# Expert rows kept in one of six buffers, weights put in per slot, and a thirteenth expert slot

## The diff under test

- Gather and scatter of a pair use the same one of six buffers. The result is put into it as `share * x1 + (down product)`; share is ALPHA at the rows of a token's first choice and 0 at those of its second.
- The choice weight multiplies the hidden rows, with a weight for each slot, made by ten more matmuls of the slot table.
- At the end the two rows are only added; x1 is not loaded again, and its four scaled matmul pairs are gone.
- A thirteenth slot holds expert weights, in space that the first layer norm's parameters and part of the arena had; the second layer norm's parameters are loaded after pair 11.
- Both halves of the last pair's rows are written by VectorE (before, ScalarE copied one). VectorE's loop over pairs is written out.

```diff
@@ -47,7 +47,8 @@
 NE, NG, EPG = 32, 4, 8
 CAP = 64
 PAIRS = NE // 2
-SLOTS = 12
+SLOTS = 13
+ROWS_IN = 6
 OVT = (2 * T) // CAP + 1
 OVP = (OVT + 1) // 2
 COLS = PAIRS + OVP
...
@@ -201,6 +202,12 @@
             at = RING + (s + 5) % 8 * EW
             return arena[:, at:at + EW]
 
+        def gate_up_of(s):
+            return expert(s)[:, 0:2 * D] if s < 12 else arena[:, EW:RING]
+
+        def down_of(s):
+            return expert(s)[:, 2 * D:EW] if s < 12 else scratch[:, 0:D]
+
         xa_hi, xa_lo = under(0, [("xa_hi", [P, KD, T]), ("xa_lo", [P, KD, T])])
         oh_lo, oh_hi = under(0, [("slot_in_pair", [P, 2 * TT, P]), ("pair_of_slot", [P, 2 * TT, EVEN])])
         eq_hi, = under(2048, [("in_pair", [P, 2 * TT, EVEN])])
...
@@ -220,15 +227,13 @@
         kv_s = tile3(XT, 4, 1024)
         rst = arena[:, XT + 4096:XT + 4352].rearrange("p (u v) -> p u v", u=2)
         xgT = work[:, 2048:4096].rearrange("p (u k t) -> p u k t", u=2, k=KD)
-        yo = work[:, 4352:6400].rearrange("p (u n) -> p u n", u=2)
         sg = work[:, 6400:6656].rearrange("p (u n) -> p u n", u=2)
         hid = work[:, 6656:6912].rearrange("p (u n) -> p u n", u=2)
         hidT = work[:, 6912:7168].rearrange("p (u n) -> p u n", u=2)
         picked = arena[:, RING:RING + 8 * D].rearrange("p (t g n) -> p t g n", t=4, g=2)
-        dg = work[:, 8192:8704].rearrange("p (g t n) -> p g t n", g=2, t=4)
 
         w_ring = sb("w_ring", [P, 4, D])
-        xg = [work[:, 7168:8192], w_ring[:, 3, :], work[:, 0:1024], work[:, 1024:2048]]
+        xg = [work[:, 7168:8192], w_ring[:, 3, :], work[:, 0:1024], work[:, 1024:2048], work[:, 4352:5376], work[:, 5376:6400]]
         w_hi2, w_lo2 = under(CO["cmask"][0], [("w_hi2", [P, D]), ("w_lo2", [P, D])])
         assert CO["cmask"][0] + 2 * D <= CO["sdecay"][0]
         cst = sb("cst", [P, NCONST])
...
@@ -256,9 +261,10 @@
         pt_n = tile3(spare + 512, 3, P)
         oTs = tile3(spare + 896, 4, NS)
         lg_s = sb("lg_s", [P, NS + PAST])
-        scaled_id = lg_s[:, 0:P]
-        stack_s = lg_s[0:3 * NS, P:P + NS]
-        wcol = lg_s[:, 2 * P:2 * P + 2 * TT + 1]
+        stack_s = lg_s[0:2 * NS, P:P + NS]
+        wsl, csl = (lg_s[:, at:at + COLS] for at in (P + NS, P + NS + COLS))
+        wsl_o, csl_o = (lg_s[:, at:at + 1] for at in (P + NS + 2 * COLS, P + NS + 2 * COLS + 1))
+        eq_w = work[:, 2560:2560 + 2 * TT * EVEN].rearrange("p (n e) -> p n e", n=2 * TT)
 
         gng = arena[:, 2048:2048 + G]
         stage = scratch[:, 0:1088].rearrange("p (u t) -> p u t", u=2)
...
@@ -267,6 +273,7 @@
         x1T = w_ring[:, 3, :].rearrange("p (k t) -> p k t", k=KD)
         ln_g = scratch[:, 0:1024]
         ln_b = scratch[:, 1024:2048]
+        ln2g, ln2b = w_ring[:, 0, :], w_ring[:, 1, :]
         rtr = work[:, 4096:6400]
         logs = work[:, 6700:6700 + TT * 36].rearrange("p (t n) -> p t n", t=TT)
 
...
@@ -661,8 +666,8 @@
             GU = 2 * D
 
             def load_parts(s, rows):
-                sp.dma_start(expert(s)[:, 0:GU], rows[:, 0:GU]).then_inc(s_e[s], 16)
-                sp.dma_start(expert(s)[:, GU:EW], rows[:, GU:EW]).then_inc(s_ed[s], 16)
+                sp.dma_start(gate_up_of(s), rows[:, 0:GU]).then_inc(s_e[s], 16)
+                sp.dma_start(down_of(s), rows[:, GU:EW]).then_inc(s_ed[s], 16)
 
             for s in range(3):
                 load_parts(s, experts_d[s])
@@ -680,8 +685,10 @@
             for s in range(3, 8):
                 load_parts(s, experts_d[s])
             sp.wait_ge(s_x1, TT)
-            sp.dma_start(ln_g, ln2_g.partition_broadcast(P)).then_inc(s_ln2, 16)
-            sp.dma_start(ln_b, ln2_b.partition_broadcast(P)).then_inc(s_ln2, 16)
+            sp.wait_ge(s_x1s, 16 * (TT - 1))
+            sp.wait_ge(s_ln1, 48)
+            sp.wait_ge(s_x1t, TT + 1)
+            load_parts(12, experts_d[12])
 
 
             def next_experts(n):
...
@@ -690,17 +697,18 @@
             def refill_down(n):
                 sp.wait_ge(s_dn, n + 1)
                 for e in next_experts(n):
-                    sp.dma_start(expert(e % SLOTS)[:, GU:EW], experts_d[e][:, GU:EW]).then_inc(s_ed[e % SLOTS], 16)
-
-            for n in range(11):
+                    sp.dma_start(down_of(e % SLOTS), experts_d[e][:, GU:EW]).then_inc(s_ed[e % SLOTS], 16)
+
+            for n in range(10):
                 sp.wait_ge(s_gu, n + 2)
                 for e in next_experts(n):
-                    sp.dma_start(expert(e % SLOTS)[:, 0:GU], experts_d[e][:, 0:GU]).then_inc(s_e[e % SLOTS], 16)
+                    sp.dma_start(gate_up_of(e % SLOTS), experts_d[e][:, 0:GU]).then_inc(s_e[e % SLOTS], 16)
                 if n > 0:
                     refill_down(n - 1)
-            refill_down(10)
+            refill_down(9)
             sp.wait_ge(s_dn, 12)
-            sp.dma_start(x_tm[:, 0:3], x1_d[0:3 * P].rearrange("(t p) n -> p t n", p=P)).then_inc(s_x, 16)
+            sp.dma_start(ln2g, ln2_g.partition_broadcast(P)).then_inc(s_ln2, 16)
+            sp.dma_start(ln2b, ln2_b.partition_broadcast(P)).then_inc(s_ln2, 16)
 
             sp.wait_ge(s_nov, 1)
             nov = sp.value_load(ev_i[0:1, 2 * OVP:2 * OVP + 1], min_val=0, max_val=OVP)
...
@@ -1151,14 +1159,6 @@
             mm(rank_of[:, 1:TT], before, sel[:, 1:TT], start=False, stop=True, skip_group_check=True
                ).then_inc(s_pre, 1)
 
-            pe.wait_ge(s_wt, 1)
-            for g in range(2):
-                for c in range(2):
-                    mm(ps[c * CAP:(c + 1) * CAP, 5, g * TT:(g + 1) * TT], ident[:, g * CAP:(g + 1) * CAP], wts[:, c, :],
-                       start=True, stop=True, skip_group_check=True)
-            mm(ps[NS:2 * NS, 5, 2 * TT:2 * TT + 1], ident[:, 0:NS], wts[:, 0, TT - 1:TT], start=True, stop=True,
-               skip_group_check=True).then_inc(s_wc, 1)
-
             stay_active(17)
             for n in range(2 * TT):
                 if n % TT == 0:
@@ -1169,15 +1169,20 @@
                 r = P if n < 2 * TT - 1 else NS
                 m = mm(ps[:, 4, 0:EVEN], oh_lo[0:r, n], eq_hi[0:r, n], start=n == TT, stop=n == 2 * TT - 1)
             m.then_inc(s_ohu, 1)
-            stay_active(21)
-
-
-            def turn_tokens(n, u, par, bank=0):
-                pe.wait_ge(s_gx[u], par)
+            pe.wait_ge(s_wt, 1)
+            for n in range(2 * TT):
+                r = P if n % TT < TT - 1 else NS
+                m = mm(ps[:, 5, 0:EVEN], oh_lo[0:r, n].bitcast(F32), eq_w[0:r, n], start=n == 0, stop=n == 2 * TT - 1)
+            m.then_inc(s_ohu, 1)
+            stay_active(14)
+
+
+            def turn_tokens(n, bank=0):
+                pe.wait_ge(s_gx[n % 4], 16 * (n // 4 + 1))
                 if bank == 0:
                     pe.wait_ge(s_xc, n)
                 for k in range(KD):
-                    m = tr(ps[:, bank + k // 4, (k % 4) * P:(k % 4 + 1) * P], xg[u][:, k * P:(k + 1) * P], P)
+                    m = tr(ps[:, bank + k // 4, (k % 4) * P:(k % 4 + 1) * P], xg[n % ROWS_IN][:, k * P:(k + 1) * P], P)
                 m.then_inc(s_xt, 1)
 
             def gate_up(slots, u, loaded):
...
@@ -1239,31 +1244,21 @@
                     down(PAIRS + i, (0, 1), 0, loaded=False)
 
             pe.wait_ge(s_dg, 1)
-            pe.wait_ge(s_yl, 1)
             pe.wait_ge(s_ye, PAIRS + nov + 2)
-            pe.wait_ge(s_x, 48)
-            def scaled_x1(t):
-                for half in range(2):
-                    mm(ps[:, 2 * t + half, :], scaled_id, x_tm[:, t, half * 512:(half + 1) * 512], start=True, stop=True,
-                       skip_group_check=True)
-
-            for t in range(3):
-                scaled_x1(t)
-            for _ in range(8):
+            for _ in range(28):
                 mm(ps[:, 7, 0:P], ident, ident, start=True, stop=True)
             for t in (4, 0, 1, 2, 3):
-                if t == 2:
+                if t == 3:
                     pe.wait_ge(s_cen, 1)
-                    scaled_x1(3)
                 pe.wait_ge(s_yg[t], 32)
                 for half in range(2):
                     cols = slice(half * 512, (half + 1) * 512)
                     if t == 4:
-                        m = mm(ps[0:NS, 6 + half, :], stack_s, x_tm[0:3 * NS, t, cols], start=True, stop=True)
+                        m = mm(ps[0:NS, 6 + half, :], stack_s, x_tm[0:2 * NS, t, cols], start=True, stop=True)
                         continue
                     for g in range(2):
-                        m = mm(ps[g * CAP:(g + 1) * CAP, 2 * t + half, :], dg[:, g, t], picked[:, t, g, cols],
-                               start=False, stop=True, skip_group_check=True)
+                        m = mm(ps[g * CAP:(g + 1) * CAP, 2 * t + half, :], C("fold2"), picked[:, t, g, cols],
+                               start=True, stop=True, skip_group_check=True)
                 m.then_inc(s_fz, 1)
 
 
...
@@ -1499,9 +1494,6 @@
             with act.Fori(1, 3) as i:
                 four_pairs(i)
             four_pairs(3, last=True)
```

(134 more changed lines are left out.)

## The computation

```python
x1 = layer_norm(ALPHA * x + token_mixer(x), ln1_g, ln1_b)
g_w = softmax(x1 @ w_rg + b_rg)[argmax]            # one of 4 groups
e_w = softmax(top_k(expert logits of that group, 2)) * g_w
hid = silu(x1 @ w_eg[e]) * (x1 @ w_eu[e])          # 1024 -> 128, for the two chosen e
out = sum over the two e of (hid * e_w[e]) @ w_ed[e]   # 128 -> 1024
y   = layer_norm(ALPHA * x1 + out, ln2_g, ln2_b)
```

## The kernel as it stood

| | before |
|---|---|
| time, median of 3 runs | 627.39 us (627.28 to 627.57) |
| the profiled execution | 625.35 us |
| its span | 623.5 us |
| TensorE matmuls busy | 602.8 us (97%) |
| VectorE busy | 300.3 us (48%) |
| ScalarE busy | 146.1 us (23%) |
| GpSimd busy | 69.6 us (11%) |
| mean granted TensorE clock | 0.99 |
| HBM read, written | 115.96 MB, 17.43 MB |

### One profiled run, no edit

How to read it: one execution, slowest core, us unless ns; L and a number is a source line. 1 busy time by engine, 2 the same in 40 slices (tenths; PEclk the granted TensorE clock), 3 DMA queues, 4 the chain that set the end, 5 groups by cost and what they waited for, 6 DMA issues and landing times.

```text
span 623.5 us, 10523 instructions
## 1 busy us (share of the span) xinstructions
PE 602.8 (97%) x4255; PEld 490.9 (79%) x4255; DVE 300.3 (48%) x593; ACT 146.1 (23%) x300; POOL 69.6 (11%) x74
## 2 busy tenths in 40 slices
PE   8999999999999999999999999999988999999974
PEld 8999777689997666999999999888888655555431
DVE  5434442444328888624354545565478122222237
ACT  4001010310026648500011122221020322222122
POOL 0101400300014000000000000000002233231115
PEclk9999999999999999999999999999988999999998
DMA  8625122135513848122434312199498799999765
GB/s 346 243 96 160 69 83 67 68 134 191 177 60 115 239 143 255 61 80 75 154 120 134 119 51 96 41 400 414 159 355 310 271 404 418 416 414 417 285 256 213
DMA packets 46240, 126.39 MB, mean 203 GB/s; under 512 B 6162, under 2 KB 19602, under 8 KB 41970
## 3 DMA queue, kind: packets, MB, share of 16 engines
q1 hardware_dynamic: 40240, 113.96, 49.6%
q0 software_dynamic: 4608, 8.92, 4.0%
q10 hardware_dynamic: 1346, 2.86, 1.3%
HBM read 115.96 MB, written 17.43 MB: 214 GB/s over the span
## 4 chain that ended last, share of the span: by engine, by line
PE 90%; DVE 4%; DMA 3%; issue 1%; ACT 1%; SPq 0%; POOLq 0%; DVEq 0%
PE ps L752 10%; PE ps L754 10%; PE ps L753 10%; PE ps L1189 9%; PE ps L747 6%; PE ps L1204 4%; PE ps L841 4%; PE ps L842 4%; PE ps L843 4%; PE ps L1052 3%; PE ps L1051 3%; PE ps L1053 3%; PE ps L1112 2%; PE ps L1114 2%; PE ps L1113 2%; PE ps L888 2%
## 5 line engine op out<-in xcount | busy, mean ns | idle before, releaser
L752 PE MATMUL ps<-xa_hi,w_hi 128*128 128x272 f32 x496 | 144.0, 290 | 0.0
L754 PE MATMUL ps<-xa_hi,w_lo 128*128 128x272 f32 x496 | 143.4, 289 | 0.0
L753 PE MATMUL ps<-xa_lo,w_hi 128*128 128x272 f32 x496 | 143.0, 288 | 0.0
L1649 DVE CAST w_hi<-w_ring 128x1024 fp32r<-128x1024 f32 x49 | 35.1, 716 | 135.8 <-PE ps L754 65.3
L752 PEld LDWEIGHTS ps<-xa_hi,w_hi 128*128 128x128 f32 x496 | 93.6, 189 | 1.3 <-issue 1.0
L753 PEld LDWEIGHTS ps<-xa_lo,w_hi 128*128 128x128 f32 x496 | 93.6, 189 | 0.0
L754 PEld LDWEIGHTS ps<-xa_hi,w_lo 128*128 128x128 f32 x496 | 93.4, 188 | 0.0
L1651 DVE TENSOR_TENSOR w_lo<-w_ring,w_hi 128x1024 fp32r<-128x1024 f32 x49 | 61.7, 1259 | 1.7
L1189 PE MATMUL ps<-arena,work 128*64 128x256 f32 x416 | 51.2, 382 | 0.3 <-ACT work L1476 0.3
L1588 POOL DMA_INDIRECT work<-x_rows,idx_i x12 | 12.3, 1027 | 305.4 <-DVE idx_i L2060 278.1
L1189 PEld LDWEIGHTS ps<-arena,work 128*64 128x64 f32 x416 | 30.9, 137 | 14.0 <-ACT work L1476 0.5
(11 more groups left out here) (314 smaller groups left out, 992.7 us busy)
## 6 DMA issues: line engine op xcount, KB each, us to landing
w_ring<-w_tiles SPq DMA_DIRECT2D x52, 512.0 KB, 3.6
arena<-experts SPq DMA_DIRECT2D x26, 1024.0 KB, 13.9
arena<-experts SPq DMA_DIRECT2D x26, 512.0 KB, 17.4
arena<-kT_pool SPq DMA_DIRECT2D x16, 256.0 KB, 3.3
out<-arena SPq DMA_DIRECT2D x4, 1024.0 KB, 6.4
arena<-v_pool SPq DMA_DIRECT2D x16, 256.0 KB, 3.0
arena<-token_rows SPq DMA_DIRECT2D x8, 512.0 KB, 7.0
arena<-w_out SPq DMA_DIRECT2D x5, 512.0 KB, 4.5
```

The costliest lines, as they stand in the source:

```text
L752: mm(out, w_hi[b][:, w], x_hi[:, k_x, cols], start=start, stop=False)
L753: mm(out, w_hi[b][:, w], x_lo[:, k_x, cols], start=False, stop=False)
L754: return mm(out, w_lo[b][:, w], x_hi[:, k_x, cols], start=False, stop=stop)
```

## Timing with the edit

Change in run time: +0.83%.

The changed kernel is slower: 632.09 to 633.40 us in three of its four first runs, median of all four 632.85 us, against 627.48 us (627.28 to 627.96) for the kernel before. The ratio is 1.0083, interval 1.0050 to 1.0116. A fourth run took 678.84 us at a mean granted clock of 0.839 and is left out of the ratio; the other three have a median of 632.29 us. Timed again later beside other kernels, the changed kernel stood at 1.0087 (1.0054 to 1.0120).

A forecast was written before the change was run, and what follows sets the result against it. The prediction took TensorE to bound the kernel through the pair loop, with its 6.75 us step unchanged. Terms of 0.9 ahead of the loop, plus 0.2 and minus 0.4 after it, made 0.7 us more: 628.0 us, range 625.8 to 631.5.

The forecast's parts named there:

- Fourteen filler instructions go, twenty come at the same pace of 0.155 us, 0.9 us more: Ahead of the pair loop: 2.2 us of filler goes, ten fp32 products add 3.1 us, so first turning 0.9 us later.
- The pair loop costs what it cost: Pair loop: matmuls unchanged, VectorE's two writes of about 0.69 us fit inside a 6.75 us step; sixteen steps cost the same.
- VectorE alone writes the last rows, 0.2 us more: After the loop: the wait for an older scatter goes, VectorE writes both halves, ending at 593.85 instead of 593.62 us.
- The wait of VectorE for tile 2 comes back, 0.4 us less: Tail: without x1's reload and matmuls, the 0.37 us that VectorE waited for tile 2 is saved.
- The rest of the tail stays: Tail after the last writes: scatter, reload and five norms were to stay as before, adding nothing.
- The strongest way to the slow side was the gathers waiting for scatters, about 636 us: Pair loop: gather n awaits scatter n-6; with 11 us transfers TensorE waits some 3 us in several steps; slower had chance 0.28.
- The freed traffic lets the last scatter and the reloads land sooner: Tail, strongest way to faster: x1's freed DMA traffic saves 2 us, giving about 626 us; faster had chance 0.18.

## Afterwards

### Why the prediction was wrong

It forecast 628.0 us, between 625.8 and 631.5; measured were 632.85 us, a ratio of 1.0083 (5.2 us). Two stretches of the program matter. Ahead of the pair loop TensorE runs the index products, which make the slot table, and then filler: products of the identity with 128 columns whose results nobody uses. There the change put in ten products of 26 columns (twenty instructions), which give each slot its choice weight. The tail is what follows the last down product.

**The main cause: TensorE's granted clock ahead of the pair loop.** The ten narrow fp32 products that make the slot weights were put where the clock had just fallen to 1.2 GHz, in place of wide filler that used to bring it back. The clock stayed at 0.50 from about 478 to 488 us, instead of to 481, and the stretch from the last index products to the first turning of rows took 12.0 us instead of 7.9. With the ten products put alone into the old kernel it took 12.0 us as well, and the time rose by a factor of 1.0061 (1.0034 to 1.0087). With the products taken out of the changed kernel (its outputs then lack the choice weights) its ratio fell from about 1.0085 to 1.0036. With the products kept but the wide filler ahead of them, they took 2.47 us instead of 4.77; that kernel's ratio, 1.0058, does not stand apart from 1.0083. So of the loss of 5.2 us, about 3 to 4 us are these products and the clock under them.

Part of the 4.1 us between those two profiles is luck. The half clock lasted 3.4 us in the kernel before, but 6.8 us in both profiles of the changed kernel without the products, whose code here is the same. With the products ahead of the filler it lasted 10.2 us in three profiles and 6.8 in a fourth. The stretch took 7.9, 9.4 and 8.8 us without the products (mean 8.7) and 12.0, 12.0, 12.0 and 10.5 with them (mean 11.6), which is 2.9 us apart. The times of single runs point the same way. The kernel before took 629.9 to 630.7 us in the three runs with a mean granted clock of 0.978 or 0.979, and 623.6 to 625.5 us at 0.990 or 0.991. The changed kernel took 631.6 to 632.3 us in the four at 0.978 or 0.979. So at the same mean clock it is only some 1.7 us slower, and the rest of its loss goes with the clock.

That it is the width of the new products that keeps the clock down is an argument, not a finding: they also have other operands than the filler, and no run changes their width alone.

**A second cause, smaller and less certain: the clock in the tail.** The old tail had wide products (x1 scaled by ALPHA) between the last pair and the sums; they were off the path and seemed to be worth nothing. With them gone, TensorE was quieter while it waited for the loads (it idled 1.4 and 1.6 us ahead of the samples' and the first tile's sum, where before it idled only ahead of the latter, 1.1 us), and in two of four profiles with the new tail its clock was at 0.50 while the first tile's sum ran: 3.00 and 3.35 us instead of 1.94. Tails of 33.0 and 33.1 us stand against 31.4 and 31.3 where it did not fall. With six idle products as wide as the old ones put back, and one more ahead of the first tile's sum, where the old tail had none, the changed kernel's tail took 30.7 us, and the kernel 630.09 us, a ratio of 1.0043 (1.0023 to 1.0063). That interval overlaps the changed kernel's own (1.0050 to 1.0116), and a quicker issue of the sample loads had a part in it. With both causes taken away it was 626.91 us, a ratio of 1.0012 (0.9991 to 1.0034). So the two parts together account for the whole within the noise, though intervals of some 0.25% either way do not give their split closely.

The Trainium skill, in "TensorE: Matmul & The Clock Gate", Part 1: The HAM clock gate (the "warmup" mystery), says that the default state is the throttled one and that activity releases it, and that the number of slow matmuls of one kernel differs from run to run. The traces agree with both. The clock fell to 0.50 after TensorE had idled 1.4 to 2.1 us and run short groups of products, and came back while wide filler ran; the same instructions took 12.0, 12.0 and 10.5 us in three profiles. But TensorE was also busy all through the 4.77 us of the new products, and there the clock stayed at 0.50.

The steps of the prediction, one by one:

- *Fourteen filler instructions go, twenty come at the same pace of 0.155 us, 0.9 us more.* This is the step that failed: it measured 4.1 us in the two profiles, and 2.9 to 3.8 us by the comparisons with and without the products. The pace was no property of the instructions but a mean over two clocks. Filler takes 0.116 us at full clock (56 in 6.52 us in the new tail); in the old kernel it ran at 0.50 at first and at 1.00 after. The new ones took 0.24 us each at 0.50, the clock stayed there while they ran, and most of the filler behind them ran at 0.50 as well. At full clock the products take 2.5 us in place of 1.6 us of filler (14 times 0.116), so the 0.9 us would have about held.
- *The pair loop costs what it cost.* Right: 108.15 us against 108.11, a step of 6.75 us.
- *VectorE alone writes the last rows, 0.2 us more.* Right: from the end of the last down product to the end of the writes it took 1.44 us against 1.22.
- *The wait of VectorE for tile 2 comes back, 0.4 us less.* Right: from the first tile's statistics to the last step 12.01 us against 12.49.
- *The rest of the tail stays.* Missed, for it left out what the removed products did for the clock. The wide products were taken to be off the path and priced only by VectorE's wait. The tail took 1.9 us more in all: 1.1 from a slower issue of the sample loads and 1.0 from the first tile's sum at half clock, with the 0.2 more and 0.5 less of the two terms above.
- *The strongest way to the slow side was the gathers waiting for scatters, about 636 us.* They do wait, seven times and 9.1 us, and the slowest gather took 10.8 us (9.7 before), but TensorE never waited for rows. The kernel did end slower, but by another mechanism.
- *The freed traffic lets the last scatter and the reloads land sooner.* It did not. The scatter took 3.17 us in both kernels, and from the issue of the first tile's loads to its sum it took 5.4 us in both.

What stays open is why the issue of a load in the tail took 1.2 to 1.6 us instead of 0.42 in three of the changed kernels' profiles. It cost about 1 us where it came, and no run isolates it.

### What to carry to other kernels

A duration of a TensorE instruction read from a trace belongs to a clock: before multiplying it, read the granted clock of the stretch, and ask what the new instructions will do to it. Here short matmuls of few columns, put where the clock had just fallen, were paid at half clock, and the clock stayed down longer; behind wide filler they were paid at full clock. Wide products that look useless and lie off the path should not be removed before it is seen what the clock does without them. And freed buffers and saved traffic bought nothing that could be told from the noise here, around a loop in which TensorE waited for nothing.

### What the runs showed of the hardware

- The twenty instructions of the ten fp32 products with 26 columns took 4.77 us at a granted clock of 0.50 and 2.47 us at 1.00. That is 0.12 us each at 1.00, and the filler with 128 columns took no longer (56 in 6.52 us, 0.116 us each).
- Where the clock falls differs between executions of the same code, and the time with it: the stretch from the last index products to the first turning took 7.9, 9.4 and 8.8 us in three profiles without the weight products, with the clock at 0.50 for 3.4, 6.8 and 6.8 us.
- The kernel before, at 627.28 to 627.96 us in its first runs, took 624.5 to 630.7 us in 31 later ones, the slowest at a mean granted clock of 0.978 and the fastest at 0.991. A difference of 1 us between two profiles of this kernel proves little; the stretch where it arises has to be found.
